# Steps of the output projection placed between groups of the sample tile's narrow products

**Trace summary.** The page is one execution under the profiler, slowest core; times in us unless marked ns, Lnnn a source line. Parts: engine busy times, 40 slices in busy tenths (PEclk is TensorE's granted clock), DMA queues, the critical chain, the costliest instruction groups (busy, mean ns, idle before and its releaser), DMA issues.

```text
span 1391.7 us, 17338 instructions
## 1 busy us (share of the span) xinstructions
PE 1338.7 (96%) x6116; PEld 581.0 (42%) x6116; DVE 504.9 (36%) x1067; ACT 215.6 (15%) x432; POOL 54.2 (4%) x103
## 2 busy tenths in 40 slices
PE   6999998888999999999999999999999999999997
PEld 5764787653633333333333333333333333333332
DVE  2583446643472222433223332223332233322233
ACT  2450001031021111111111111111111111111111
POOL 5100001000200000000000000000000000000000
PEclk8999999769599999999999999999999999999998
DMA  8231111112679999999999999999999999999931
GB/s 260 71 120 61 61 61 68 70 76 78 234 311 414 421 422 422 422 422 422 422 422 422 422 422 422 422 422 422 422 422 422 421 422 421 422 422 423 422 143 38
DMA packets 83636, 438.82 MB, mean 315 GB/s; under 512 B 15130, under 2 KB 22439, under 8 KB 34426
## 3 DMA queue, kind: packets, MB, share of 16 engines
q1 hardware_dynamic: 83610, 438.47, 77.5%
HBM read 433.41 MB, written 5.02 MB: 315 GB/s over the span
## 4 chain that ended last, share of the span: by engine, by line
PE 93%; DVE 4%; issue 1%; ACT 1%; SPq 1%; DMA 0%; POOLq 0%; POOL 0%; ACTq 0%; DVEq 0%
PE bank L1089 33%; PE bank L1099 16%; PE bank L590 8%; PE bank L1079 7%; PE bank L1053 6%; PE bank L1109 3%; PE bank L1191 2%; PE bank L760 2%; PE bank L588 2%; PE bank L1061 1%; PE bank L1069 1%; PE bank L803 1%; PE bank L932 1%; PE bank L669 1%; PE bank L1031 1%
## 5 line engine op out<-in xcount | busy, mean ns | idle before, releaser
L1089 PE MATMUL bank<-ring,SC 128*64 128x512 f32 x2048 | 479.1, 600 | 0.7 <-ACT va L1374 0.7
L1089 PEld LDWEIGHTS bank<-ring,SC 128*64 128x64 f32 x2048 | 133.5, 136 | 282.0 <-issue 277.2
L1099 PE MATMUL bank<-ring,SC 128*64 128x512 f32 x1024 | 226.8, 595 | 0.0
L2007 DVE TENSOR_TENSOR SC<-bank,bgu 128x256 f32<-128x256 f32 x128 | 48.1, 417 | 432.9 <-PE bank L1109 432.9
L1999 DVE TENSOR_TENSOR X<-X,bank 128x512 f32<-128x512 f32 x180 | 115.1, 679 | 97.2 <-PE bank L1079 97.2
L1099 PEld LDWEIGHTS bank<-ring,SC 128*64 128x64 f32 x1024 | 70.7, 137 | 133.3 <-issue 133.3
L590 PE MATMUL bank<-xT,ring 128*128 128x320 f32 x384 | 114.2, 445 | 4.7 <-ACTq L1283 3.7
L1079 PE MATMUL bank<-SC 64*128 64x512 f32 x360 | 101.6, 641 | 0.0
L1053 PE MATMUL bank<-XS,SC 128*64 128x512 f32 x396 | 90.6, 592 | 0.7 <-issue 0.7
L590 PEld LDWEIGHTS bank<-xT,ring 128*128 128x128 f32 x384 | 71.7, 194 | 33.5 <-ACTq L1283 5.6
L1383 ACT ACTIVATE SC<-bank 128x512 f32<-128x512 f32 x33 | 19.7, 597 | 407.1 <-PE bank L1053 407.1
(11 more groups left out here) (462 smaller groups left out, 1049.1 us busy)
## 6 DMA issues: line engine op xcount, KB each, us to landing
ring<-in_expert_w_gu SPq DMA_DIRECT2D x256, 1024.0 KB, 15.3
ring<-in_expert_w_down SPq DMA_DIRECT2D x128, 1024.0 KB, 16.1
ring<-in_w_in SPq DMA_DIRECT2D x7, 2048.0 KB, 7.8
ring<-in_w_out SPq DMA_DIRECT2D x2, 2048.0 KB, 8.4
ring<-in_ple_gate_w SPq DMA_DIRECT2D x4, 1024.0 KB, 11.8
out_gdn_s<-ring SPq DMA_DIRECT2D x1, 2048.0 KB, 9.5
X<-in_x_prompt SPq DMA_DIRECT2D x2, 512.0 KB, 3.8
SC<-in_ple_w SPq DMA_DIRECT2D x1, 1024.0 KB, 5.1
```

What stands on the lines that cost most here:

```text
L1089: last = mm(PB[j][SL * h:SL * h + SL, :], xg[:, c % 4, c // 4, :], w[:, FF * h + 512 * j:FF * h + 512 * j + 512], start=(c == 0), stop=(c ...
L1099: last = mm(PB[4][SL * h:SL * h + SL, :], act_t[:, 2 * (c - NGU) + kk, :], w[:, D * kk + 512 * h:D * kk + 512 * h + 512], start=(c == NGU ...
L2007: ins = V.tensor_tensor(out[:, 4 * i:4 * i + 4, :], PB[2 + i][:, :].rearrange("p (k h s) -> p k h s", k=4, h=2)[:, :, h, :], bgu[:, c0 + 4 ...
```

**Starting point.**

| what | value |
|---|---|
| time, median of 3 runs | 1393.56 us |
| the profiled execution's own time | 1393.41 us |
| its span | 1391.7 us |
| TensorE matmul busy | 1338.7 us, 96% of the span |
| VectorE busy | 504.9 us, 36% |
| ScalarE busy | 215.6 us, 15% |
| share of TensorE in the chain that ended last | 93% |
| granted TensorE clock, mean | 0.968 |

**Task.**

```python
# gated DeltaNet, one chunk; S is the old state of each sequence and head
v_new = u_c - einsum('bhld,bhdv->bhlv', w_c, S)
o_c = einsum('bhld,bhdv->bhlv', qg_c, S) + einsum('bhij,bhjv->bhiv', qk_c, v_new)
# mLSTM, one chunk; C is the old state
num = e_inter[..., None] * einsum('bhld,bhdv->bhlv', q_c, C) + einsum('bhij,bhjv->bhiv', s, v_c)
...
mix = jnp.concatenate([_merge(o_a), _merge(h_b)], axis=-1)
x = x + mix @ w_out[i]          # output projection, 1024 x 1024
x = x + _moe(...)               # top 4 of 32 experts
```

**Change tried.** Five steps of tile 0's second output half (8 to 12) are moved into the two loops over the narrow products: one behind each group of eight mLSTM products, and one behind each of the first three groups of eight DeltaNet products. The other three (13 to 15) are spread singly over the three places where the eight stood. No product is added or taken away, and no other engine's program is changed.

```diff
@@ gdn_state_sample
                     for s in range(NSEQ):
                         c = 256 + LS * s
                         last = mm(both[:, :, h, s, :], S[:, s, h, :], qkv[:, h:h + 5:4, c:c + LS], start=True, stop=True)
+                    if h < 3:
+                        w_out_part(0, 10 + h, 11 + h)
                 last.then_inc(sem("wqST_ps"), 1)
@@ m_old_state_sample
                     for s in range(NSEQ):
                         c = 256 + LS * s
                         mm(heads[:, 2 * q:2 * q + 2, s, :], Cs[:, s, q, 0:DK], qm[:, 2 * q:2 * q + 2, c:c + LS], start=True, stop=True)
+                    w_out_part(0, 8 + q, 9 + q)
@@ TensorE's order of work
             gdn_state_sample()
             m_last_max(2)
-            w_out_part(0, 8, 10)
             m_turn_scores(2)
+            w_out_part(0, 13, 14)
             turn_state_sample()
-            w_out_part(0, 10, 13)
+            w_out_part(0, 14, 15)
             gdn_o(2)
             m_num(2)
             m_old_state(2)
             m_forget_sample()
-            w_out_part(0, 13, 16)
+            w_out_part(0, 15, 16)
             gdn_state_update(0)
```

**Estimate beforehand.** TensorE, at half clock, was taken as the bound: 5.8 to 6.7 us more ahead of the DeltaNet output, less VectorE's 1.05 us wait, left about 5.2 us on the path, giving 1398.8 us, range 1390 to 1402.

**Outcome.** Change in run time: +0.40%.

The kernel after takes 1398.78 us (median of six runs, 1397.76 to 1399.88) against 1393.50 us before: a ratio of 1.0040, 95% interval 1.0029 to 1.0052. It is slower by 5.3 us. The profiled execution took 1397.76 us, its span is 1396.0 us against 1391.7 us, and TensorE's mean granted clock is 0.965 against 0.968. The six runs after lie in two groups of three, 1397.76 to 1398.09 and 1399.47 to 1399.88 us, and the median falls between them; the profiled execution is of the lower group.

The account below looks back on a forecast made before the run.

Parts of the forecast that it names:

- the clock would stay at half through the mix: TensorE's narrow groups of 3.5 us with single 1.89 us steps between: clock stays at 0.50, returning only behind the stretch.
- The sum of the steps: Ahead of the DeltaNet output: seven steps at 12.3 to 13.2 us instead of five at 6.5 us, 5.8 to 6.7 us more.
- The wait that goes: At the prompt tile's last sum, one step instead of three stands ahead, so VectorE's wait of 1.05 us goes.
- What follows shifts as a whole: Behind the changed stretch, everything shifts by the path's about 5.2 us, since the expert loop keeps TensorE busy.
- The way to the other side: Wide steps lift the clock after the second group, remaining narrow passes run nearly double pace: about 1386 us; chance 0.16 faster.
- the number of steps ahead of the output alone is the cost: Follow-up's rival: two more steps ahead of the DeltaNet output cost, whatever the clock; about 1393.5 us with five; no chance given.
- One step of the reasoning: In the trace before, the clock rises at about 295 us, after some six microseconds of wide steps and 128-column turns.

**Why the prediction was right.**

**The main cause.** TensorE's granted clock is 0.50 (1.2 of 2.4 GHz) when the first narrow product starts, and stays there through all of them. Each of the five output-projection steps set between them therefore takes 1.89 us, against 0.92 us for a step at full clock, and one at a time they don't lift the clock. The last narrow product ends 9.1 us later (297.84 instead of 288.76 us), and the clock comes back only behind it, at about 302.6 us instead of 295 us. That less wide work stands behind them didn't delay it here: it rose 4.7 us after the last narrow product, against 6.3 us before; with no wide step left directly behind them (the three later ones back in one place) it was 11.7 us. With the five steps taken out from between the narrow groups and put behind them as one block, the rest of the change left as it is, they took 6.19 us instead of 9.45 us, the path from the first narrow product to the output of the sample tile's DeltaNet took 31.22 us instead of 35.94 us (30.64 us before), and the ratio to the kernel before fell from 1.0040 to 1.0016.

**That the clock would stay at half through the mix: right.** The granted clock is 0.50 from the first narrow product to 302 us in the kernel after. The narrow products didn't bring it down: it fell at about 265.0 us, 2.4 us ahead of the first of them. No products run faster for the mixture: eight narrow ones still take 3.43 to 3.60 us. The Trainium skill, "TensorE: Matmul & The Clock Gate", Part 1, gives the gate these same two levels and says that activity releases it; this trace agrees on the levels (0.50 and 1.00), but being busy was not enough here, since TensorE was busy in 4.00 of 4.00 us at 0.50.

**The sum of the steps: right.** The prediction set seven steps ahead of the DeltaNet output, slow but for perhaps the last, at 12.3 to 13.2 us, against five at 6.5 us. In the chain of waits they are 5 x 1.89 + 2.00 + 0.98 = 12.43 us against 3.71 + 2.58 = 6.29 us, 6.1 us more. From the first narrow product to the output the path grew from 30.64 us (267.02 to 297.66) to 35.94 us (267.39 to 303.33), by 5.3 us; the narrow products' share of the chain shrank by 0.7 us, since a group and the steps beside it overlap by 0.16 to 0.20 us in the rows. The forecast had no term for this.

**The wait that goes: right.** The prediction took 1.05 us off, since one step instead of three stands ahead of the last sum of prompt tile 0 (VectorE adds the finished bank to the tile). VectorE waited 1.05 us there before and doesn't after. From the output to the sample tile's next turn (a transposing product) the path is 313.92 - 303.33 = 10.59 us against 309.37 - 297.66 = 11.71 us, 1.1 us less.

**What follows shifts as a whole: right.** From that turn to the expert loop's main products it is 82.93 us (313.92 to 396.85) after and 83.13 us (309.37 to 392.50) before. The path's sum is 5.3 - 1.1 - 0.2 = 4.0 us, and 0.37 us more lie ahead of the narrow products: 4.35 us, which is the difference of the two profiled executions. That is 0.8 us under the 5.2 us forecast, by the narrow products' 0.7 us above all. The medians differ by 5.3 us, and that this is so near to the forecast is in part luck: three executions of the kernel after lie at 1397.8 to 1398.1 us, three at 1399.5 to 1399.9 us, and none at the median between them. The profiled one is of the lower group; no trace of the upper one was taken, so the last microsecond isn't assigned.

**The way to the other side: not taken.** The strongest rival that the prediction named was that the wide steps lift the clock after the second group, at about 1386 us. With two steps instead of one behind each of the first four groups the clock did rise once, at the end of the first pair, and eight narrow products took 1.85 us; but it fell again seven microseconds later, the fourth pair didn't lift it, and the median was 1395.95 us, still not faster than the 1392.76 us of the kernel before beside it.

**That the number of steps ahead of the output alone is the cost: refuted.** The prediction's sum counts these steps, and the two more are part of it. But with the three later steps put back into one place, five steps instead of seven stand ahead of the output, and the kernel took 1402.75 us, a ratio of 1.0066. The path to the output was then 33.9 us, 2 us shorter than with seven, but the clock stayed at 0.50 until about 311.7 us, the output's products took 1.97 us instead of 1.08 us, and from the output to the next turn it was 15.6 us instead of 10.6 us.

**One step of the reasoning was too narrow.** The prediction read from one trace that the clock comes back after some six microseconds of wide work. With the five steps in a block it came back 3.3 us after they began (289.5 to 292.8 us), and with pairs once 3.2 us after (271.4 to 274.6 us). The forecast didn't fail by it, since single steps left the clock at 0.50 in both kernels that have them between the narrow groups.

**What to carry to other kernels.**

In these traces wide steps were worth most in one piece behind the stretch of narrow products: five took 6.19 us there, the clock came back inside them, and what came next ran at it. Spread singly among the narrow products the same five took 9.45 us and lifted nothing. Before mixing, price a moved step at the clock of the place where it will run, and look at what brought the clock back in the old order.

**What was not expected.**

The clock fell in the middle of unbroken work: with pairs of wide steps between groups of eight narrow products TensorE was busy in 2.00 of 2.00 us around 281.4 us, in the middle of a pair, and its clock went from 1.00 to 0.50. Lifting the clock and holding it are two things, and a later pair of 3.76 us at the low clock didn't lift it again.

The point of the rise moves between executions against the same work. Behind the sample tile's next turn the kernel before and the kernel with the five steps in a block run the same five wide steps, from the same time on (309.99 and 309.98 us); the clock rose about 5.5 us after their start in the one and 3.3 us in the other, and they took 7.27 and 6.20 us. The times spread as well (1390.2 to 1397.6 us for the kernel with pairs, 1391.3 to 1395.5 us for the kernel before), as widely as the effect studied, so medians of many runs were needed; that the one spread comes from the other isn't shown. The Trainium skill, "TensorE: Matmul & The Clock Gate", Part 1, says that the gate's watching doesn't restart with the kernel and that the transition varies from run to run for that reason; these runs agree that it varies, and none shows the reason.
